# Neighbourhood attention: VectorE's reciprocal and head product in another place of its loop

### What does this kernel compute?

```python
# latent tokens: one grid row of 64 queries, 8 grid rows of keys, 256 cached keys
s_loc = jnp.einsum('bhqd,bhkd->bhqk', qr, kb).astype(F32) * scale + bias
s_ctx = jnp.einsum('bhqd,bhpd->bhqp', qr, k_ctx).astype(F32) * scale
p = jax.nn.softmax(jnp.concatenate([s_loc, s_ctx], axis=-1), axis=-1).astype(v.dtype)
return (jnp.einsum('bhqk,bhkd->bhqd', p[..., :n_loc], vb)
        + jnp.einsum('bhqp,bhpd->bhqd', p[..., n_loc:], v_ctx.astype(v.dtype)))
# context tokens: plain softmax attention among the 128 of them
```

### What does the change do?

In VectorE's loop the reciprocal of pair j's sums is taken ahead of both maxima of pair j + 1, and the product of pair j - 1 between these two maxima, where it stood behind them. No instruction is added or taken away, and the other engines' programs are unchanged.

```diff
             for j in range(J):
+                invert(j)
                 if j + 1 < J:
                     biased_max(j + 1, 0)
-                invert(j)
+                if j >= 1:
+                    mixed_out(j - 1)
                 if j + 1 < J:
                     biased_max(j + 1, 1)
-                if j >= 1:
-                    mixed_out(j - 1)
                 turned_out(j, 1)
                 turned_out(j, 0)
             mixed_out(J - 1)
```

### What did one profiled run look like?

One profiled execution on the slowest core, in us unless ns is written; L12 is line 12 of the kernel. 1 busy time (PEld: TensorE's weight loads), 2 busy tenths in 40 slices (PEclk: granted clock), 3 DMA queues, 4 the chain that ended last, 5 costly groups with the idle time before them and its releaser, 6 DMA issues. The chain is left out here.

```text
span 1707.3 us, 34220 instructions
## 1 busy us (share of the span) xinstructions
PE 1540.4 (90%) x15131; PEld 1304.7 (76%) x15131; DVE 869.6 (51%) x1380; ACT 567.7 (33%) x867; POOL 223.0 (13%) x203
## 2 busy tenths in 40 slices
PE   5899999837999897899969998589999999999995
PEld 2899999826777634788854555389999999999995
DVE  2612451155666423556432434757666676666771
ACT  3611221064555501222221101144344543445440
POOL 0100000002110004567100000001121111211111
PEclk7999999968999989999999998689999999999998
DMA  9300114442110241000014323746778767777662
GB/s 346 121 26 1 50 50 37 18 99 26 23 23 2 101 149 33 6 3 4 4 63 164 133 77 116 290 154 214 243 229 250 249 215 242 229 251 248 214 197 37
DMA packets 121010, 210.88 MB, mean 124 GB/s; under 512 B 39647, under 2 KB 51079, under 8 KB 120735
## 3 DMA queue, kind: packets, MB, share of 16 engines
q1 hardware_dynamic: 107695, 175.03, 32.6%
q0 software_dynamic: 9216, 33.56, 7.6%
q10 hardware_dynamic: 3952, 0.10, 0.2%
HBM read 180.73 MB, written 28.92 MB: 123 GB/s over the span
## 5 line engine op out<-in xcount | busy, mean ns | idle before, releaser
L2455 PE MATMUL psum<-hgT_high,unit_high 128*128 128x256 f32 x1024 | 291.2, 284 | 2.0 <-ACT hgT_high L2370 2.0
L2456 PE MATMUL psum<-hgT_low,unit_high 128*128 128x256 f32 x1024 | 289.9, 283 | 0.0
L2457 PE MATMUL psum<-hgT_high,unit_low 128*128 128x256 f32 x1024 | 289.8, 283 | 0.0
L2403 DVE TENSOR_TENSOR unit_low<-arena,unit_high 128x2048 fp32r<-128x2048 f32 x96 | 215.5, 2287 | 36.2 <-ACT unit_high L2364 36.2
L2455 PEld LDWEIGHTS psum<-hgT_high,unit_high 128*128 128x128 f32 x1024 | 196.1, 192 | 3.0 <-ACT hgT_high L2370 2.4
L2456 PEld LDWEIGHTS psum<-hgT_low,unit_high 128*128 128x128 f32 x1024 | 196.0, 191 | 0.6
L2457 PEld LDWEIGHTS psum<-hgT_high,unit_low 128*128 128x128 f32 x1024 | 196.1, 191 | 0.0
L2364 ACT CAST unit_high<-arena 128x2048 fp32r<-128x2048 f32 x96 | 177.5, 1918 | 24.9 <-PEq L2717 19.1
L653 PE MATMUL psum<-w_high,hT_high 128*128 128x256 f32 (+3 forms) x504 | 143.8, 285 | 9.1 <-DVE hT_low L570 9.1
L653 PE MATMUL psum<-w_high,hT_low 128*128 128x256 f32 (+3 forms) x504 | 143.5, 285 | 0.0
L653 PE MATMUL psum<-w_low,hT_high 128*128 128x256 f32 (+3 forms) x504 | 143.3, 284 | 0.0
(11 more groups left out here) (315 smaller groups left out, 2903.4 us busy)
## 6 DMA issues: line engine op xcount, KB each, us to landing
arena<-in_w_gate SPq DMA_DIRECT2D x32, 1024.0 KB, 12.2
arena<-in_w_up SPq DMA_DIRECT2D x32, 1024.0 KB, 5.9
arena<-in_w_down SPq DMA_DIRECT2D x32, 1024.0 KB, 7.6
arena<-in_w_ada SPq DMA_DIRECT2D x8, 2048.0 KB, 8.5
arena<-in_w_ada SPq DMA_DIRECT2D x8, 1024.0 KB, 13.4
arena<-in_x_sample SPq DMA_DIRECT2D x16, 512.0 KB, 11.7
w_whole<-in_w_in SPq DMA_DIRECT2D x8, 1024.0 KB, 5.8
out_y<-arena SPq DMA_DIRECT2D x10, 512.0 KB, 5.1
```

The lines of the kernel that those rows point to most:

```text
L2403: nc.vector.tensor_tensor(s.unit_low[j % UNIT_X], s.unit_x[j % UNIT_X], s.unit_high[j % UNIT_H].bitcast(F32), ALU.subtract).then_inc(low_d ...
L2455: nc.tensor.matmul(out, w[0], x[0], start=first, stop=False)
L2456: nc.tensor.matmul(out, w[0], x[1], start=False, stop=False)
L2457: return nc.tensor.matmul(out, w[1], x[0], start=False, stop=last)
```

### How long did it take before?

| | before |
|---|---|
| median of three runs | 1709.13 us |
| profiled execution: its own time | 1709.2 us |
| its span | 1707.3 us |
| mean granted TensorE clock | 0.948 |
| TensorE matmul busy | 1540.4 us (90%) |
| TensorE weight load busy | 1304.7 us (76%) |
| VectorE busy | 869.6 us (51%) |
| ScalarE busy | 567.7 us (33%) |
| attention, 450 to 475 us of the span: TensorE / VectorE / ScalarE busy | 24.80 / 17.44 / 14.46 us |
| attention, 475 to 500 us: the same | 22.61 / 16.30 / 13.55 us |

### What did the forecast say?

TensorE was taken to set the pace, with 14.7 us of waits at most removable. Six-block pairs win 2.4 us, seven-block pairs lose 1.6; it took 1.6 us net gain: 1707.5 us, 1700 to 1714 in 8 of 10 cases.

### Faster or slower?

Run time stayed within half a per cent, up by 0.17%.

The changed kernel took 1714.7 us in the median of 20 runs (1709.23 to 1716.01); the kernel before, in as many runs, 1711.05 us (1707.3 to 1714.17). The ratio is 1.0017, with a 95% interval from 1.0009 to 1.0024: 2.9 us slower, between 1.5 and 4.1 (the medians lie 3.65 us apart, the means 2.84). The forecast was 1.6 us faster, and its range ended at 1714.

The account below looks back on a forecast made before the run.

Parts of the forecast that it names:

- the two old waits: TensorE's weight loads waiting for VectorE's reciprocal, 8.6 us, and the former pair's product, 6.1 us; both were to go.
- a ring: Second maximum to end of ScalarE's copies 3.35 us, mix 1.53, product 0.29, with hand-overs 5.27 us; seven blocks 5.53.
- two hand-overs: Passing from engine to engine within a pair's closed chain of waits, estimated at about 0.05 us each.
- the step from six to seven blocks: Six-block pairs were to win about 0.15 us each, seven-block pairs to lose about 0.1 us each.
- the ring with six blocks: Chain from second maximum through copies, mix and product in six-block pairs: 5.27 us, against about 5.35 to 5.45 before.
- The gain of 0.15 us: Claimed for each of the 16 six-block pairs, 2.4 us in all; the four context pairs were left out.
- the mix with seven blocks: TensorE's mix in seven-block pairs, taken as 28/24 of the six-block mix: 1.79 us.
- what the ring was compared with: The pace of pairs before the change, taken as about 5.35 to 5.45 us.
- The way to the other side: Strongest counter-case: every pair bound at about 5.7 us, costing 0.3 us in 32 pairs, ending near 1719 us; no own chance.

### Why was the prediction wrong?

**The main cause.** The former pair's product was put between the next pair's two maxima. It can only start when TensorE's mix has ended (it waited 32.2 us for the mix, 8.2 before), so the second maximum waits for the mix as well, and with it the exponential, ScalarE's copies of the transposed weights, and the next mix. Maximum, exponential, copies, mix and product become one closed ring. In a pair with seven blocks it takes 1.32 + 0.98 + 1.11 + 2.09 + 0.21 = 5.71 us, where mixes followed one another in 5.48 or 5.37 us before. TensorE's mix then waited for ScalarE's copies 26.3 us (weight loads), against 4.1 before. With this move alone the kernel was 1.0012 of before (1.0002 to 1.0022), with a round of nine pairs at 47.09 us against 46.05; with the move of the reciprocal alone it was 0.9981 (0.9971 to 0.9992), at 45.73 us. Lengthening ScalarE's copies by 0.18 us lengthened all four seven-block intervals of a round by 0.18 us in the changed kernel, and in the kernel before only the one where the mix already waited for the copies.

**Right: the two old waits go, and a ring takes their place.** The forecast let TensorE's waits for the reciprocal and for the product go and closed this ring in their place. TensorE's 8.6 us for the reciprocal went to none and its 6.1 us for the product to 1.1. The ring and its members were forecast as they came, with two hand-overs of about 0.05 us by its estimate (0.06 us from copies to mix and 0.04 from mix to product in the trace), and so was the step from six to seven blocks: six gain, seven lose.

**Right in size, partly by luck: the ring with six blocks.** 5.27 us were forecast, and 5.19 to 5.20 were measured, where pairs went at 5.35 to 5.45; the next maximum starts 0.21 us after the product's start, and not its whole 0.29 us. The gain of 0.15 us that the forecast gave to all four six-block pairs of a round was 0.15 and 0.26 in two of them and nothing in the other two, and 0.46 us came around the context tile, which the forecast left out. So it is by luck that the sum, 0.87 us a round, comes near the forecast's 0.6.

**Wrong: the mix with seven blocks.** The forecast scaled the mix of six blocks by 28/24 to 1.79 us, although the timeline before had 2.05 us beside 28 matmuls. Start of mix to product took 2.09 us. The extra time is around the last local block, which has 64 keys: the weight loads stand idle 0.17 us before the 64x64 loads and 0.17 us behind them. The Trainium skill, "TensorEngine Tiling (Array Packing)", section Key Properties, says that a change of the tiling mode drains TensorE; the trace agrees, with these two gaps at the change from 128x64 to 64x64 and back. The ring then takes 5.71 us where 5.53 were forecast.

**Wrong: what the ring was compared with.** The forecast set all pairs at 5.35 to 5.45 us from mix to mix before. The interval behind the mix of tile 5, the last with seven blocks, took only 4.62 us, since TensorE then transposes six blocks and scores the context tile, 0.49 us of matmuls; there the next mix already waited 0.66 us (weight loads) for ScalarE's copies. With the ring this interval takes 5.59 us. It alone loses 0.97 us, more than the other three seven-block ones together (0.24, 0.34, 0.22). So seven blocks lose 1.77 us a round instead of 0.4, and the sum turns: +1.77 - 0.87 = +0.90 us a round, 3.6 in four rounds; from the first mix to the last product the traces have 4.07 us more, since the fourth round has no gain of 0.46 us around a context tile. The runs have 2.9 (1.5 to 4.1). Either error alone turns the forecast's sum. A ring of 5.71 us beside 5.35 to 5.45 before costs 16 pairs 4.2 to 5.8 us, and a ring of 5.53 us beside the intervals measured before costs 1.28 us a round, 5.1 in four; 2.4 us were to be won. The forecast's own sum was 2.4 - 1.6 = 0.8 us, and it took 1.6 because small pairs have shorter maxima and exponentials; that did make the ring 5.59 instead of 5.71 us in two intervals of a round, and both lost. The way to the other side that the forecast named, a ring at 5.7 us in all pairs, is what happened, but in the seven-block pairs alone.

**Why the reciprocal alone gives so little.** It takes away waits of 8.6 us of weight loads, 2.1 of them ahead of the first mix, and a round gets 0.32 us shorter, 1.3 us in four. TensorE comes to the next wait earlier: for the product at the transposes of head 0 it stood 11.3 us of weight loads instead of 6.1. The Trainium skill, "Perfetto Trace Analysis", section Optimization Strategy, tells the reader to find what a gap waits for and to make that dependency start sooner; with the reciprocal alone the trace shows that its gap went when this was done, and that the time followed only in part, because the next dependency behind the gap was nearly due.

**Not settled.** In the one trace of the kernel before, first maximum to first mix took 14.36 us; in the changed kernel 11.64, and in the four variants (either move alone, and the cut of the copies in both kernels) 11.94 to 12.07. TensorE had stood until 391.3 us in the trace before and until 391.7 in the changed one, and then worked, in the kernel before with a wait of 1.41 us of matmuls for the first reciprocal. Its granted clock was 0.5 (1.2 GHz) up to 400 us and 1.0 (2.4 GHz) from 402 on in the one, 0.5 up to 394 and 1.0 from 396 on in the other. The kernel before with only the copies cut runs the same order, was at 1.0 from 394 us on and took 12.00 us, so the change isn't shown to move the rise. All five ratios are 1.2 to 2.4 us better than the stretch from first mix to last product in the traces: +2.9 against +4.07 us for the change, +2.1 against +4.47 for the product alone, -3.2 against -1.16 for the reciprocal alone, +7.5 against +8.91 and -1.4 against +0.68 with the copy cut in the changed kernel and in the one before. A mostly late rise of the clock in the kernel before would explain that; one trace of it can't show it. The rest of the difference between the two profiled spans lies in stages whose instructions are the same, and single runs of the kernel before range over 6.9 us.

### What carries over to other kernels?

An instruction that is put between two others of an engine's program hands its own wait to everything behind it. Before moving one, follow what is behind it round through the other engines until the chain comes back to what it waits for, add up that ring from the timeline, and compare it with each kind of iteration, the shortest first, not with their mean. Here the shortest seven-block interval, 4.62 us, lost the most. Read a duration for a size from a row of that size: the row for 28 matmuls was there, 2.05 us, and scaling the one for 24 gave 1.79, enough by itself to turn the forecast's sign.

### What did the runs show of the hardware?

With the copy of head 1's weights cut, four copies of 128 columns from PSUM on ScalarE, one behind the other, took with the following copy of 512 columns 1.23 us, where two copies of 512 took 1.05: cutting a copy in four cost 0.18 us, although a single copy of 128 columns is listed with 258 ns and one of 512 with 577. Copies in a row overlap, and their listed durations can't be added.
